# The first stage of a fused mixer layer, from split products on weights to plain float32 products on the landed tiles

**Profiler page.** How to read it: one execution, slowest core, us unless ns; L and a number is a source line. 1 busy time by engine, 2 the same in 40 slices (tenths; PEclk the granted TensorE clock), 3 DMA queues, 4 the chain that set the end, 5 groups by cost and what they waited for, 6 DMA issues and landing times.

```text
span 516.4 us, 4354 instructions; the slowest of 8 cores (499.2 to 516.4 us)
## 1 busy us (share of the span) xinstructions
PE 411.8 (80%) x1644; PEld 325.6 (63%) x1644; DVE 392.4 (76%) x366; ACT 235.6 (46%) x237; POOL 9.4 (2%) x11
## 2 busy tenths in 40 slices
PE   3046596586577799999999999998999777979780
PEld 3035474465455577778888878886786665758460
DVE  1367798697598759878878636899978879978656
ACT  3222313313312365577665514775866744754230
POOL 0000000000000000000000000031000000000000
PEclk9658889787977788888888859999999899997976
DMA  8999999999999999999999847999999999999922
GB/s 233 298 320 350 341 323 310 343 348 328 338 339 315 347 339 345 343 338 340 336 309 317 259 150 258 322 352 337 343 352 343 327 326 343 347 343 328 289 108 81
DMA packets 24692, 160.25 MB, mean 310 GB/s; under 512 B 3008, under 2 KB 3136, under 8 KB 6368
## 3 DMA queue, kind: packets, MB, share of 16 engines
q1 hardware_dynamic: 23760, 157.42, 90.5%
q10 hardware_dynamic: 912, 2.56, 1.9%
HBM read 158.92 MB, written 1.05 MB: 310 GB/s over the span
## 4 chain that ended last, share of the span: by engine, by line
PE 48%; DMA 30%; DVE 15%; ACT 3%; issue 1%; SPq 1%; DVEq 0%; ACTq 0%
DMA raw<-w_mod 17%; PE ps L739 14%; PE ps L740 13%; PE ps L741 13%; DVE lo L523 8%; DMA raw<-w_out 6%; DMA raw<-w_up 6%; DVE raw L514 5%; ACT hi L361 3%; PE ps L744 2%; PE ps L810 2%; PE ps L828 2%; SPq L305 1%; PE ps L841 1%; PE ps L840 1%
## 5 line engine op out<-in xcount | busy, mean ns | idle before, releaser
L523 DVE TENSOR_TENSOR lo<-raw,hi 128x2048 fp32r<-128x2048 f32 (+2 forms) x104 | 226.1, 2185 | 62.7 <-ACT hi L361 62.4
L361 ACT CAST hi<-raw 128x2048 fp32r<-128x2048 f32 (+2 forms) x104 | 187.2, 1807 | 102.4 <-PE ps L741 41.8
L739 PE MATMUL ps<-hi,u_own 128*128 128x512 f32 x328 | 149.2, 455 | 73.8 <-DVE lo L523 73.4
L514 DVE CUSTOM_DVE_ANT_0 raw<-raw,c,columns_sb 128x2048 f32<-128x2048 f32 x48 | 112.6, 2347 | 41.4 <-DMA raw<-w_mod 41.3
L740 PE MATMUL ps<-lo,u_own 128*128 128x512 f32 x328 | 143.2, 436 | 0.0
L741 PE MATMUL ps<-hi,u_own 128*128 128x512 f32 x328 | 142.6, 435 | 0.0
L739 PEld LDWEIGHTS ps<-hi,u_own 128*128 128x128 f32 x328 | 71.3, 217 | 100.6 <-DVE lo L523 74.3
L741 PEld LDWEIGHTS ps<-hi,u_own 128*128 128x128 f32 x328 | 71.4, 218 | 16.1
L740 PEld LDWEIGHTS ps<-lo,u_own 128*128 128x128 f32 x328 | 71.8, 219 | 13.9 <-issue 0.2
L378 ACT CAST u_halo<-u_raw 128x128 fp32r<-128x128 f32 x16 | 4.8, 299 | 112.8 <-DVE u_raw L544 112.8
L739 PE MATMUL ps<-hi,y_t 128*128 128x512 f32 x64 | 26.6, 416 | 10.1 <-DVE lo L523 10.0
(11 more groups left out here) (91 smaller groups left out, 233.9 us busy)
## 6 DMA issues: line engine op xcount, KB each, us to landing
raw<-w_in SPq DMA_DIRECT2D x68, 1024.0 KB, 12.7
raw<-w_mod SPq DMA_DIRECT2D x48, 1024.0 KB, 12.0
raw<-w_up SPq DMA_DIRECT2D x16, 1024.0 KB, 16.4
raw<-w_out SPq DMA_DIRECT2D x10, 1024.0 KB, 17.0
raw<-w_out SPq DMA_DIRECT2D x8, 512.0 KB, 17.1
x_in<-xt ACTq DMA_DIRECT2D x4, 512.0 KB, 10.3
raw<-w_out SPq DMA_DIRECT2D x8, 256.0 KB, 15.9
arena<-w_grp SPq DMA_DIRECT2D x1, 1024.0 KB, 13.6
```

Source lines behind the costliest of these rows:

```text
L361: nc.scalar.copy(hi[:, m % HI, cols], raw[:, s, cols]).then_inc(w_hi, 1)
L514: nc.vector.tensor_tensor_reduce(out=tile, in0=tile, in1=c2[:], scale=0.5, scalar=bias[:, n:n + 1], op0=ALU.mult, op1=ALU.add, accum_out=m ...
L523: nc.vector.tensor_tensor(lo[:, s, cols], raw[:, s, cols], hi[:, m % HI, cols].bitcast(F32), ALU.subtract).then_inc(w_lo, 1)
L739: nc.tensor.matmul(ps[:, bank], a_hi, w_hi_part, start=first, stop=False)
```

**Timings so far.**

| | before |
|---|---|
| median of 3 runs | 515.51 us (515.47 to 522.31) |
| the profiled execution (span of the slowest core) | 516.4 us |
| other cores' spans | 499.2 to 516.4 us |
| TensorE (PE) busy | 411.8 us, 80% |
| VectorE (DVE) busy | 392.4 us, 76% |
| ScalarE (ACT) busy | 235.6 us, 46% |
| moved by DMA | 160.25 MB, mean 310 GB/s |

**Reference program.**

```python
def _layer(x, c, w_ada, b_ada, w_in, w_pool_grp, pool_scale, sinks, w_pool_up, w_attn_up, w_out, ln_g, ln_b):
    mod = jax.nn.silu(c) @ w_ada + b_ada
    shift, scale, gate = jnp.split(mod, 3, axis=-1)
    u = x * (1 + scale[:, None, :]) + shift[:, None, :]
    h = u @ w_in
    p_in, p_gate, q, k, v, a_gate, g_merge = jnp.split(
        h, [OFF_PGATE, OFF_Q, OFF_K, OFF_V, OFF_AGATE, OFF_MERGE], axis=-1)
    y_pool = _pool_mixer(p_in, w_pool_grp, pool_scale) * jax.nn.silu(p_gate)
    y_attn = _sliding_window_attention(q, k, v, sinks) * jax.nn.silu(a_gate)
    g_pool, g_attn = jnp.split(jax.nn.sigmoid(g_merge), N_BRANCHES, axis=-1)
    merged = g_pool * (y_pool @ w_pool_up) + g_attn * (y_attn @ w_attn_up)
    out = merged @ w_out
    return _layernorm(DEEPNORM_ALPHA * x + gate[:, None, :] * out, ln_g, ln_b)
```

**Change tried.**

- The first stage multiplies raw float32 tiles by float32 u, one matmul in place of three. Nothing is split into `hi` and `lo` there for the weights.
- u is written over x in the same buffer. u of the own tokens is still split, for the second stage.
- The halo of p_in is made for 32 tokens only: four matmuls, each with 256 columns and with 32 output rows of its own, into one bank. The band matrix of the halo grows from 32 to 128 rows.
- The four tiles of (`in`, 1), the first gate chunk, move from the head of the second stage into the first stage, one behind each tile of (`in`, 0). The product goes to bank 5. Places in the second stage are counted from its new start.

```diff
--- before.py
+++ after.py
@@ -69,16 +69,16 @@
     if _k % KT == KT - 1:
-        WEIGHTS.append(("in", 0, _k // KT))
+        WEIGHTS += [("in", 0, _k // KT), ("in", 1, _k // KT)]
 N1 = len(WEIGHTS)
-WEIGHTS += [("in", c, q) for c in range(1, 13) for q in range(QUARTERS)] \
+WEIGHTS += [("in", c, q) for c in range(2, 13) for q in range(QUARTERS)] \
     + [("up", c, q) for c in range(4) for q in range(QUARTERS)] \
...
-GATE_AFTER = (2, 7, 12, 17, 22, 27, 32, 38, 44, 49, 53, 57, 60, 69, 73, 76)
+GATE_AFTER = (2, 7, 12, 17, 22, 27, 31, 36, 41, 46, 50, 53, 56, 65, 69, 72)
@@ -101,9 +101,9 @@
 AT_YP = 34
-AT_LN = (40, 46)
-AT_GATE = (53, 55, 60, 79)
-AT_Z = (72, 74, 77)
+AT_LN = (36, 42)
+AT_GATE = (49, 51, 56, 75)
+AT_Z = (68, 70, 73)
@@ -122,11 +122,9 @@
         m_t = u_own
-        u_halo = sb("u_halo", [P, 2, 2, T], F32R)
         y_t = sb("y_t", [P, 2, NK, T], F32R)
...
         merge_tanh = x_in
-        u_raw = sb("u_raw", [P, 2, 2 * T])
         c2 = sb("c2", [P, D])
@@ -149,10 +147,12 @@
         x_chunk = x_in[:, :].rearrange("p (k n) -> p k n", k=NK)
+        u_full = x_chunk
         negmax, sinkexp, den, rden = (small[:, n] for n in range(4))
...
         kv = arena[:, 0:1024].rearrange("p (h n) -> p h n", h=2)
-        pool_in = arena[:, 1024:3072].rearrange("p (h n) -> p h n", h=2)
+        pool_in = arena[:, 1024:2048]
+        pool_halo = arena[:, 2048:2304]
         q = arena[:, 3072:4096]
@@ -262,6 +262,10 @@
+        def gate_bank(n):
+
+            return n % 2 if n else 5
+
         def used(*tile):
@@ -277,9 +281,9 @@
             if m < NW - TAIL:
-                return [(m, slice(0, TILE))]
+                return [(m - N1, slice(0, TILE))]
             whole = sum(len(pieces(INDEX[tile])) for tile in WHOLE if INDEX[tile] < m)
-            return [(NW - TAIL + n - whole, cols) for n, cols in pieces(m)]
+            return [(NW - TAIL - N1 + n - whole, cols) for n, cols in pieces(m)]
@@ -343,7 +347,7 @@
             act.dma_start(cst[:], consts).then_inc(cst_landed, 16)
-            act.dma_start(band_halo[P - 32:], band_in).then_inc(band_landed, 16)
+            act.dma_start(band_halo[:], band_in).then_inc(band_landed, 16)
             act.dma_start(sink[:], sinks[0].partition_broadcast(P)).then_inc(sink_landed, 16)
@@ -353,7 +357,8 @@
                     wait_landed(act, ("w", m))
-                wait(act, w_used, m - HI + 1)
+                if m - HI >= N1:
+                    act.wait_ge(w_used, m - HI + 1)
                 for n, (_, cols) in enumerate(parts(m)):
@@ -372,26 +377,20 @@
-                act.wait_ge(u_made, k + 1)
-                if k >= 2:
-                    act.wait_ge(w_used, used("first", 0, k - 2))
-                nc.scalar.copy(u_halo[:, k % 2, 0], u_raw[:, k % 2, 0:T])
-                nc.scalar.copy(u_own[:, 0, k], u_raw[:, k % 2, T:]).then_inc(u_hi, 1)
-                split_w(INDEX["first", 0, k])
                 if k < 4:
-
                     act.wait_ge(x_turned, k + 1)
                     nc.scalar.copy(z[:, k * NB:(k + 1) * NB], ps[:, 7]).then_inc(x_copied, 1)
-                if k % KT == KT - 1:
-                    split_w(INDEX["in", 0, k // KT])
+                act.wait_ge(u_made, k + 1)
+                nc.scalar.copy(u_own[:, 0, k], u_full[:, k, T:]).then_inc(u_hi, 1)
...
                 act.wait_ge(w_used, used("first", 0, NK - 1))
+                nc.scalar.copy(kv[:, 0], ps[:, 1]).then_inc(evac_act, 1)
                 nc.scalar.copy(kv[:, 1], ps[:, 0]).then_inc(evac_act, 1)
-                nc.scalar.copy(kv[:, 0], ps[:, 1]).then_inc(evac_act, 1)
-                nc.scalar.copy(pool_in[:, 1, 0:NB], ps[:, 2]).then_inc(evac_act, 1)
-                nc.scalar.copy(pool_in[:, 1, NB:], ps[:, 3]).then_inc(evac_act, 1)
+                nc.scalar.copy(pool_in[:, 0:NB], ps[:, 2]).then_inc(evac_act, 1)
+                nc.scalar.copy(pool_in[:, NB:], ps[:, 3]).then_inc(evac_act, 1)
+                gate(0)
@@ -405,7 +404,7 @@
                 act.wait_ge(w_used, used("in", 1 + n, QUARTERS - 1))
-                nc.scalar.activation(silu[:, 1 - n // 2, n % 2 * NB:(n % 2 + 1) * NB], ps[:, n % 2], ACT.Tanh,
+                nc.scalar.activation(silu[:, 1 - n // 2, n % 2 * NB:(n % 2 + 1) * NB], ps[:, gate_bank(n)], ACT.Tanh,
                                      scale=0.5).then_inc(gate_tanh, 1)
@@ -471,7 +470,7 @@
                      AT_YP + 2: [lambda: split_y(0, 1)], UP0 + 4: [load_sqrt]}
-            for n in range(4):
+            for n in range(1, 4):
                 steps.setdefault(POS["in", 1 + n, 3] + 2, []).append(lambda n=n: gate(n))
@@ -525,9 +524,7 @@
                 dve.wait_ge(u_hi, k + 1)
-                nc.vector.tensor_tensor(u_halo[:, k % 2, 1], u_raw[:, k % 2, 0:T], u_halo[:, k % 2, 0].bitcast(F32),
-                                        ALU.subtract)
-                nc.vector.tensor_tensor(u_own[:, 1, k], u_raw[:, k % 2, T:], u_own[:, 0, k].bitcast(F32), ALU.subtract
+                nc.vector.tensor_tensor(u_own[:, 1, k], u_full[:, k, T:], u_own[:, 0, k].bitcast(F32), ALU.subtract
                                         ).then_inc(u_lo, 1)
@@ -535,32 +532,28 @@
                     split_u(k - 1)
-                    split_w(INDEX["first", 0, k - 1])
                 mod_column(2 * k + 1)
-                if k and k % KT == 0:
-                    split_w(INDEX["in", 0, k // KT - 1])
                 dve.wait_ge(x_landed[k // 4], 16)
+                dve.wait_ge(x_turned, k // 4 + 1)
                 dve.wait_ge(mod_made, 2 * k + 2)
-                nc.vector.tensor_scalar(u_raw[:, k % 2], x_chunk[:, k], mod[:, 2 * k:2 * k + 1],
+                nc.vector.tensor_scalar(u_full[:, k], x_chunk[:, k], mod[:, 2 * k:2 * k + 1],
                                         mod[:, 2 * k + 1:2 * k + 2], ALU.mult, ALU.add).then_inc(u_made, 1)
             split_u(NK - 1)
-            split_w(INDEX["first", 0, NK - 1])
-            split_w(INDEX["in", 0, QUARTERS - 1])
...
                 nc.vector.tensor_copy(q[:, 0:NB], ps[:, 6]).then_inc(evac_dve, 1)
-                nc.vector.tensor_copy(pool_in[:, 0, 0:NB], ps[:, 4]).then_inc(evac_dve, 1)
-                nc.vector.tensor_copy(pool_in[:, 0, NB:], ps[:, 5]).then_inc(evac_dve, 1)
-                dve.wait_ge(w_used, N1)
+                nc.vector.tensor_copy(pool_halo, ps[:, 4, 0:2 * T]).then_inc(evac_dve, 1)
+                dve.wait_ge(w_used, used("in", 0, QUARTERS - 1))
                 nc.vector.tensor_copy(q[:, NB:], ps[:, 7]).then_inc(evac_dve, 1)
+                gate(0)
...
                 dve.wait_ge(gate_tanh, n + 1)
-                nc.vector.scalar_tensor_tensor(half, half, 1.0, ps[:, n % 2], ALU.add, ALU.mult).then_inc(gate_made, 1)
+                nc.vector.scalar_tensor_tensor(half, half, 1.0, ps[:, gate_bank(n)], ALU.add, ALU.mult).then_inc(gate_made, 1)
                 if n >= 2:
@@ -764,7 +757,7 @@
             pe.wait_ge(pscale_made, 2)
-            for m, (stage, _, k) in enumerate(WEIGHTS[:N1]):
+            for m, (stage, chunk, k) in enumerate(WEIGHTS[:N1]):
                 if stage == "first" and k < 4:
@@ -772,27 +765,32 @@
                     ins.then_inc(x_turned, 1)
-                pe.wait_ge(w_lo, m + 1)
+                s = slot(("w", m))
+                wait_landed(pe, ("w", m))
                 if stage == "first":
-                    pe.wait_ge(u_lo, k + 1)
+                    pe.wait_ge(u_made, k + 1)
                     for n, bank in enumerate((0, 2, 3, 6)):
-                        columns(m, bank, u_own[:, 0, k], u_own[:, 1, k], slice(n * NB, (n + 1) * NB), k == 0,
-                                k == NK - 1)
-                    for n, bank in enumerate((1, 4, 5)):
-                        ins = columns(m, bank, u_halo[:, k % 2, 0], u_halo[:, k % 2, 1],
-                                      slice(n * NB, (n + 1) * NB), k == 0, k == NK - 1)
+                        nc.tensor.matmul(ps[:, bank], u_full[:, k, T:], raw[:, s, n * NB:(n + 1) * NB], start=k == 0,
+                                         stop=k == NK - 1)
+                    nc.tensor.matmul(ps[:, 1], u_full[:, k, 0:T], raw[:, s, 0:NB], start=k == 0, stop=k == NK - 1)
+                    for g in range(4):
+                        cols = slice(NB + g * 2 * T, NB + (g + 1) * 2 * T)
+                        ins = nc.tensor.matmul(ps[32 * g:32 * g + 32, 4, 0:2 * T], u_full[:, k, T - 32:T],
+                                               raw[:, s, cols], start=k == 0, stop=k == NK - 1)
                 else:
                     pe.wait_ge(x_copied, 4)
+                    bank = 7 if chunk == 0 else 5
                     for kk in range(KT):
-                        ins = columns(m, 7, u_own[:, 0, KT * k + kk], u_own[:, 1, KT * k + kk],
-                                      slice(kk * NB, (kk + 1) * NB), KT * k + kk == 0, KT * k + kk == NK - 1)
+                        ins = nc.tensor.matmul(ps[:, bank], u_full[:, KT * k + kk, T:],
```

(19 more changed lines are left out.)

**Forecast.** The weight stream was taken to bound the first stage, TensorE with a full ring about 185 to 375 us, then the stream again. Moved tiles and hand-over recover 3 to 7 of 13 us lost, giving 510 us, range 501 to 517.

**Effect.** The edit saved 1.3% of the run time.

| | before | after |
|---|---|---|
| median, 20 runs each | 517.22 us (514.11 to 528.43) | 509.87 us (507.52 to 521.08) |
| ratio to before | | 0.9872, 95% interval 0.9847 to 0.9897 |
| the profiled execution (slowest core) | 516.4 us | 514.8 us |
| spans of the eight cores | 499.2 to 516.4 us | 501.6 to 514.8 us |
| TensorE busy | 411.8 us, 80% | 418.3 us, 81% |

The change makes the kernel 1.3% faster, about 6.6 us.

What follows compares the result with a forecast made beforehand.

Steps and rivals of the forecast that it cites:

- All first-stage work saved on TensorE, VectorE and ScalarE is thus off the path: First stage, to about 185 us: the weight stream sets the time, TensorE work of at most 104 us staying under DMA time.
- One plain product costs at most 0.59 us: First stage: one plain matmul takes at most 0.59 us, where three float32r matmuls, 0.26 us apart, cost 0.78 us.
- Moving four tiles: From second stage, 3.1 us each (3.9 at clock 0.8), to first, 3.1 us each; second has 12 to 16 us less.
- the sum of 3 to 7 us: Whole kernel: moved tiles and hand-over together recover 3 to 7 us of the 13 us lost to the full ring.
- The hand-over: Between first and second stage: gains some 3 us, since the last tiles wait for no split.
- The full ring: About 185 to 375 us: TensorE falls behind, the ring fills and DMA drops in three slices, losing 13 us against 340 GB/s.
- A lighter first stage might lift the clock of the second: Stretch where TensorE is full: if lighter work before it lifts its clock, all 13 us go.
- The first stage at half clock: First stage: 104 us becomes 208, over its DMA's 198, time near 528 us with a dry ring; chance of slower 0.05.

**Why the time was right and its cause was not.**

The forecast was 510 us, 501 to 517, and 509.87 us came. The direction and the size are right. The mechanism named for it is not.

**The main cause.** Two losses of the weight stream became smaller together, one in each stage.

The first is the chain behind each slot in the first stage. A split tile kept its ring slot until ScalarE had rounded it, VectorE had subtracted (in turn with the column reductions of the next tiles) and TensorE had multiplied, and SyncE, which fills the slots in order, waited up to 18.2 us for one slot. With plain products on the landed tile the longest wait on that core is 9.5 us. On one chip, with TensorE lightened in the second stage of both kernels, each core moved 325 GB/s without the change and 337 with it from 60 to 180 us (means of eight cores). That is 4.2 us of transfers. The times were 513.51 and 508.33 us.

The second is the pool step in the second stage, the products of p_in with the band matrix that make the trailing means. The stretch of eight tiles that holds it takes TensorE 4 to 8 us less with the halo's band at 128 rows; more on it below.

What each is worth alone is known in part. With TensorE light in the first stage and all else as before, the first stage had its full rate, and the ratio was 0.9949; the rest of the lead went in a deeper pause at the pool step. With the plain products and the 128-row band, but the gate chunk left where it was, the ratio was 0.9845, beside 0.9855 for the whole change on the same chip. Splits do cost: with splits that nobody reads put back into the changed kernel it was 1.0298, and the transfers fell to 246 to 306 GB/s; with the move, the 128-row band and the splits kept (and part of the halo of p_in left out) it was 1.0167. Both of these split 24 tiles in the first stage, where the kernel before split 20, so they do not give the size of the old loss.

**Point by point.**

- *"All first-stage work saved on TensorE, VectorE and ScalarE is thus off the path."* This is the step that failed. I read a DMA share of 9 in tenths as "the stream sets the time". It was 0.96 to 0.99 and at 323 to 329 GB/s, and the chain of engines behind each slot was what kept it there. An engine at 66 to 83% busy can still hold a slot too long. The lost rate was 4.2 us of transfers on one chip. Removing two thirds of TensorE's first-stage products, with all splits kept, already gave 0.9949.
- *One plain product costs at most 0.59 us, less than three float32r ones at 0.78.* Wrong sign. The records that I read come in two for each product. A plain one takes 1.05 us at a granted clock of 0.81, a third more than the three it replaces, and TensorE is busier in the first stage after the change. It still fits, because TensorE had slack there.
- *Moving four tiles from where TensorE limits to where DMA limits gains 3 to 7 us.* The four tiles bring nothing measurable once the products are plain (0.9855 with the move, 0.9845 without, each within 0.005), and the kernel with the move and the splits, though it leaves part of the halo out, is 1.7% slower than before. That the sum of 3 to 7 us holds the measured 6.6 us is luck.
- *The hand-over gains some 3 us, since the last tiles wait for no split.* About right in size. On one chip TensorE starts the first tile of the second stage at 185.2 to 192.0 us over the eight cores with the old first stage and at 185.4 to 187.6 us with plain products and no move, 2.7 us earlier in the mean. It is not a gain of its own but part of the 4.2 us above.
- *The full ring costs 13 us, and only part comes back.* The size holds for the four cores granted 0.81 until about 300 us, which moved 226 to 258 GB/s from 280 to 320 us (10 to 13 us at 340 GB/s); the other four moved 288 to 307, which is 4 to 6 us. With a third of TensorE's second-stage `in` products left out the pause nearly went, but the ratio was only 0.9954, since the stream was then late from the first stage. And the pause had a cause that the prediction put at nothing, the pool step.
- *A lighter first stage might lift the clock of the second.* Not seen. Cores at 0.81 occur after the change as before, and with TensorE so light in the first stage that its clock was 0.50 to 0.60 there, the pause near 290 us came all the same, at 252 GB/s.
- *The first stage at half clock makes it slower.* It was granted 0.77 to 0.91 there over the cores, so this did not arise.

**The pool step, which I passed over in the diff.** "The band matrix of the halo grows from 32 to 128 rows" looked like a detail. The pool step's 16 products took 6.6 to 9.1 us with 32 rows for the halo and take 3.5 to 4.2 us with 128, and every trace with 32 rows (the kernel before and three variants, eight cores each) shows the clock at 0.5 inside or just behind the step; none of the seven with 128 rows does. Both together show in the eight tiles of the second stage around it: on cores that were not at 0.81 they took 33.7 to 36.8 us with 32 rows (the kernel before, and that with TensorE light in the first stage) and 29.1 to 29.4 us with 128 (the changed kernel, and that without the move). That is 4 to 8 us of TensorE time in the stretch where the ring fills. With TensorE lightened in both stages and 32 rows kept, DMA still paused there, at 284 GB/s, and the ratio was 0.9884, while the changed kernel with only the second stage lightened had 0.9811. No run changed the band alone, so what it is worth by itself is argued and not shown.

The kernel before with a lighter TensorE in the first stage had 0.9949, in the second 0.9954, in both 0.9884 (0.9836 to 0.9932), and the change has 0.9872. How the change's own gain divides between the first stage and the pool step stays open, since every kernel without splits also has the 128-row band. The step from 0.9949 to the 0.9845 of plain products without the move is the larger one, and in the traces it lies at the pool step, so its part may well be the larger.

From 200 to 240 us, before the pause, the cores of the kernel before, of the changed one and of those without the move moved 334 to 347 GB/s. The Trainium skill, "HBM Reference", Specifications (TRN2), has about 358 GB/s for each of two cores that share an HBM stack; the traces stay 3 to 7% below it.

**What to carry to other kernels.**

In a stream through a ring, look at how long each slot is held and at the longest wait of the issuing queue, not only at busy shares or at DMA's share in tenths: a rate 3.5% lower from 60 to 180 us was 4.2 us of stream time here, with no engine full. Time won for the stream early is kept only if no later stretch gives it back: the first stage's full rate alone brought 0.5%, while a small step of 16 products ran at half its pace just where TensorE was full. Dearer arithmetic that uses the landed tile as it is can beat cheaper arithmetic that needs two engines to prepare it. Count the records against the instructions of the program before taking a duration as the cost of one.

**What the runs showed of the hardware that was not expected.**

- A plain float32 product, 128x128 by 128x512, leaves two matmul records and takes 1.05 us at a granted clock of 0.81, and 0.85 us at 1.0 (two loads, 0.43 us apart, on core 5). Three float32r products take 0.78 and 0.68 us.
- Four plain products of 32 output rows by 256 columns each, in four groups of columns of the array, took 0.57 us together on core 7 at clock 1.0 (from the first of them to the next tile's first product), and 0.67 us on core 0 at 0.81.
- Products with 32 rows to contract, put alternately with 128-row ones, stood 0.42 us apart at clock 1.0 where products of 128 rows alone stand 0.22 us apart, and the granted clock fell to 0.5 in or behind them though TensorE never stopped. A band matrix with zeros in the other 96 rows was the faster way.
- A granted clock of 0.81 came in pairs of cores. Cores 4 and 7 of one die, kernel before, from 200 to 240 us:

```profile
200.00:240.00 40.00, 36.55 (x159) 28.08 (x157) 33.36 (x40) 26.22 (x37) 0.00 (x0) 1.00 1.00 346
```

```profile
200.00:240.00 40.00, 40.00 (x161) 32.52 (x160) 34.81 (x41) 24.57 (x34) 0.00 (x0) 0.81 1.00 341
```

The Trainium skill, "TensorE: Matmul & The Clock Gate", Seeing it yourself, describes a current limiter that takes a whole die to 13/16 of the clock once three of its cores run dense matmuls. The level agrees (0.8125 in the clock records); the whole die does not: cores 4 and 5 kept 1.0 while 6 and 7 had 0.81.
